# Strassen's identity for eight of the 22 gate and up tile pairs of each feed-forward block

**Profile.** How to read it: one execution, slowest core, us unless ns; L and a number is a source line. 1 busy time by engine, 2 the same in 40 slices (tenths; PEclk the granted TensorE clock), 3 DMA queues, 4 the chain that set the end, 5 groups by cost and what they waited for, 6 DMA issues and landing times.

```text
span 2028.5 us, 37353 instructions
## 1 busy us (share of the span) xinstructions
PE 2014.0 (99%) x15084; PEld 1927.0 (95%) x15084; DVE 697.2 (34%) x1093; ACT 747.9 (37%) x1210; POOL 997.4 (49%) x1257
## 2 busy tenths in 40 slices
PE   9999999999999999999999999999999999999998
PEld 8999999999899999999999999999998998888887
DVE  6222210378546222210062222103885462222102
ACT  5222222455556222232252222223555462232221
POOL 3544454475315544454374444544853155554542
PEclk9999999999999999999999999999999999999999
DMA  4322332222101322232122323321222013323321
GB/s 175 103 85 92 98 111 83 69 94 79 63 32 45 106 89 93 85 125 88 57 94 84 93 87 100 113 84 58 96 84 67 32 53 104 97 92 111 114 72 42
DMA packets 48415, 174.85 MB, mean 86 GB/s; under 512 B 5184, under 2 KB 9408, under 8 KB 48320
## 3 DMA queue, kind: packets, MB, share of 16 engines
q1 hardware_dynamic: 48176, 173.40, 26.1%
q10 hardware_dynamic: 144, 0.10, 0.0%
HBM read 171.38 MB, written 2.10 MB: 86 GB/s over the span
## 4 chain that ended last, share of the span: by engine, by line
PE 98%; DVE 1%; ACT 0%; DMA 0%; issue 0%; SPq 0%; DVEq 0%
PE ps L1588 97%; PE ps L1927 1%; DMA h<-in_x 0%; DVE osb L1535 0%; DVE xl L1545 0%; DVE tail_step L1205 0%; PE ps L1806 0%; ACT xh L778 0%; DVE probT L1503 0%; ACT prob L1061 0%; DVE small L1512 0%; DVE h L1210 0%; ACT tmp L1097 0%; ACT xh L1112 0%; DVE wlo L1239 0%
## 5 line engine op out<-in xcount | busy, mean ns | idle before, releaser
L683 POOL TENSOR_TENSOR wlo<-raw,whi 128x256 fp32r<-128x256 f32 (+2 forms) x1148 | 911.9, 826 | 787.4 <-ACT whi L748 787.4
L1588 PE MATMUL ps<-xh,whi 128*128 128x264 f32 (+2 forms) x3000 | 706.1, 298 | 3.2 <-DVE xl L1244 1.3
L1588 PE MATMUL ps<-xl,whi 128*128 128x264 f32 (+2 forms) x3000 | 703.0, 297 | 0.0
L1588 PE MATMUL ps<-xh,wlo 128*128 128x264 f32 (+2 forms) x3000 | 701.6, 297 | 0.0
L1588 PEld LDWEIGHTS ps<-xh,whi 128*128 128x128 f32 x3000 | 489.1, 188 | 21.0 <-DVE wlo L1239 2.3
L1588 PEld LDWEIGHTS ps<-xl,whi 128*128 128x128 f32 x3000 | 487.8, 188 | 14.8
L1588 PEld LDWEIGHTS ps<-xh,wlo 128*128 128x128 f32 x3000 | 487.5, 188 | 14.0
L748 ACT ACTIVATE whi<-raw 128x1024 fp32r<-128x1024 f32 (+2 forms) x289 | 321.4, 1114 | 152.5 <-PE ps L1588 152.4
L1588 PE MATMUL ps<-hidh,whi 128*128 128x264 f32 (+2 forms) x1276 | 313.6, 296 | 0.0
L1588 PE MATMUL ps<-hidh,wlo 128*128 128x264 f32 (+2 forms) x1276 | 312.3, 295 | 0.0
L1588 PE MATMUL ps<-hidl,whi 128*128 128x264 f32 (+2 forms) x1276 | 312.3, 295 | 0.0
(11 more groups left out here) (192 smaller groups left out, 1685.9 us busy)
## 6 DMA issues: line engine op xcount, KB each, us to landing
raw<-in_ffn_up SPq DMA_DIRECT2D x88, 512.0 KB, 3.5
raw<-in_ffn_down SPq DMA_DIRECT2D x64, 704.0 KB, 4.1
raw<-in_ffn_gate SPq DMA_DIRECT2D x87, 512.0 KB, 3.5
raw<-in_w_in SPq DMA_DIRECT2D x28, 512.0 KB, 3.5
raw<-in_w_out SPq DMA_DIRECT2D x16, 512.0 KB, 3.5
raw<-in_w_q SPq DMA_DIRECT2D x8, 384.0 KB, 3.3
out_t<-h SPq DMA_DIRECT2D x16, 128.0 KB, 1.7
h<-in_x SPq DMA_DIRECT2D x2, 528.0 KB, 5.1
```

Of the source, the lines that this page charges most:

```text
L683: ins = nc.gpsimd.tensor_tensor(w_lo(n)[:, at], raw[:, r, at], w_hi(n)[:, at].bitcast(F32), ALU.subtract)
L1588: return nc.tensor.matmul(o, w, x, start=start, stop=stop)
```

**Timings so far.**

| | before |
|---|---|
| time, median of 3 runs (lowest to highest) | 2030.43 us (2030.22 to 2030.52) |
| the profiled execution's own time | 2030.33 us |
| its span in the trace | 2028.5 us |
| TensorE matmul busy | 2014.0 us, 99% of the span |
| GpSimd busy | 997.4 us, 49% |
| ScalarE busy | 747.9 us, 37% |
| VectorE busy | 697.2 us, 34% |
| DMA, mean over the span | 86 GB/s |
| granted TensorE clock | 0.999 |

**Computes.**

```python
def swiglu(u, w_gate, w_up, w_down):
    return (jax.nn.silu(u @ w_gate) * (u @ w_up)) @ w_down
...
    for l in range(DEPTH):
        f = swiglu(rms_norm(h, ffn1_pre_g[l]), ffn1_w_gate[l], ffn1_w_up[l], ffn1_w_down[l])
        h = h + 0.5 * rms_norm(f, ffn1_post_g[l])
...
        f = swiglu(rms_norm(h, ffn2_pre_g[l]), ffn2_w_gate[l], ffn2_w_up[l], ffn2_w_down[l])
        h = h + 0.5 * rms_norm(f, ffn2_post_g[l])
```

**Patch.** For eight of the 22 pairs, the gate and the up tile, cut into upper and lower halves of the inner dimension, and the two halves of the tokens are taken as two matrices of 2x2 blocks. Seven block products take the place of eight, so 84 matmuls the place of 96. The sums that the identity needs are made on the chip: four sums of token blocks once in each feed-forward block (`t_sums`, `t_low`), four sums of weight blocks for each such pair (`sums`), in tiles that take slots of the ring as loaded tiles do, their low halves on VectorE (`low`), and seven additions of products, on VectorE, and one copy, on ScalarE (`strassen_sums`, `part_copy`). Such a pair takes four slots of the ring and three units of PSUM in place of two and two. The loops of four engines over the tiles are unrolled, and the waits are counted anew.

```diff
+STRASSEN = (4, 5, 7, 8, 10, 11, 12, 13)
+KH = DC // 2
+T_SUMS = 4
...
+            if m in STRASSEN:
+                TILES_OF[b, m] = (n, n + 1, n + 2, n + 3)
+                for i, kind in enumerate(("gate", "s13", "s2up", "s4")):
+                    KIND[n + i] = kind
+                    STRASSEN_N[n + i] = (len(KIND) - 1) // 4
+                tiles += [DC, DC, DC, KH]
...
+        def raw_reusable(eng, n):
+
+            if n >= RING:
+                wait_lo(eng, n - RING)
+                if KIND.get(n - RING) in ("gate", "s2up"):
+                    eng.wait_ge(w_sums, 3 * STRASSEN_N[n - RING] + 3)
...
-                            load(s0 + 2 * m, a[name + "_gate"][l, j * 2 + m], j * 4)
-                            load(s0 + 2 * m + 1, a[name + "_up"][l, j * 2 + m], j * 4)
-                    with sp.Fori(0, DC // 2) as j:
-                        for m in range(2):
-                            for q in range(2):
-                                load(s0 + 2 * FC + 2 * m + q, a[name + "_down"][l, j * 2 + m, q], j * 4)
+                    for m in range(2 if b == 0 else 0, FC):
+                        n = TILES_OF[b, m]
+                        load(n[0], a[name + "_gate"][l, m])
+                        load(n[2 if m in STRASSEN else 1], a[name + "_up"][l, m])
...
+                    if KIND.get(n) in ("s13", "s2up", "s4"):
+                        act.wait_ge(w_sums, 3 * STRASSEN_N[n] + ("s13", "s2up", "s4").index(KIND[n]) + 1)
+                    else:
+                        act.wait_ge(raw_full[r], 16 * LOADED_N[n])
...
+                sum_inputs(0)
+                for m in range(FC):
+                    n = TILES_OF[b, m]
+                    if m in STRASSEN:
+                        part_copy(m)
+                        for i in range(3):
+                            hi(n[i] + RING)
+                        silu(m)
+                        hi(n[3] + RING)
+                        hid_hi(m)
+                        continue
+                    silu(m)
...
+                        dve.wait_ge(part_added, 6 * STRASSEN_N[TILES_OF[b, m][0]] + 6)
+                    else:
...
+                def t_sums(k):
+
+                    dve.wait_ge(t_in_ready, KH * F + k + 1)
+                    dve.wait_ge(t_lo_ready, KH * F + k)
+                    (a0, nt), (a1, _) = span(trim, 0), span(trim, 1)
+                    b11, b12 = t_in[:, 0, a0:a0 + nt], t_in[:, 0, a1:a1 + nt]
+                    b21, b22 = t_in[:, 1, a0:a0 + nt], t_in[:, 1, a1:a1 + nt]
+                    t1, t2, t3, t4 = [t_sum[:, i, 0:nt] for i in range(T_SUMS)]
+                    chain.link(nc.vector.tensor_tensor(t1, b12, b11, ALU.subtract))
+                    nc.vector.tensor_tensor(t3, b22, b12, ALU.subtract)
+                    chain.link(nc.vector.tensor_tensor(t2, b22, t1, ALU.subtract))
+                    nc.vector.tensor_tensor(t4, b21, t2, ALU.subtract).then_inc(t_sum_ready, 1)
+
+                def t_low(k):
...
+                def sums(n):
+
+                    kind = KIND.get(n)
+                    if kind is None or kind == "gate":
+                        return
+                    r, q, c = n % RING, STRASSEN_N[n], KH * P
+                    left, right = slice(0, c), slice(c, 2 * c)
+                    if kind == "s13":
+                        raw_reusable(dve, n)
+                        dve.wait_ge(raw_full[(n - 1) % RING], 16 * LOADED_N[n - 1])
+                        dve.wait_ge(raw_full[(n + 1) % RING], 16 * LOADED_N[n + 1])
+                        gate_w, up_w = raw[:, (n - 1) % RING, :], raw[:, (n + 1) % RING, :]
+                        nc.vector.tensor_tensor(raw[:, r, left], up_w[:, left], up_w[:, right], ALU.add)
+                        ins = nc.vector.tensor_tensor(raw[:, r, right], gate_w[:, left], up_w[:, left], ALU.subtract)
+                    elif kind == "s2up":
+                        dve.wait_ge(w_sums, 3 * q + 1)
+                        ins = nc.vector.tensor_tensor(raw[:, r, left], raw[:, (n - 1) % RING, left],
+                                                      raw[:, (n - 2) % RING, left], ALU.subtract)
+                    else:
+                        raw_reusable(dve, n)
+                        dve.wait_ge(w_sums, 3 * q + 2)
+                        ins = nc.vector.tensor_tensor(raw[:, r, left], raw[:, (n - 3) % RING, right],
+                                                      raw[:, (n - 1) % RING, left], ALU.subtract)
+                    ins.then_inc(w_sums, 1)
+
+                def low(n):
+                    if n in LO_DVE:
+                        dve.wait_ge(hi_ready, n + 1)
+                        k = tiles[n] * P
...
+                def strassen_sums(m, part):
+
+                    n, z = TILES_OF[b, m], FIRST_U[b, m]
+                    q = STRASSEN_N[n[0]]
+                    x, y = half(tmp[4], trim, 0), half(tmp[4], trim, 1)
+                    c11, c12 = bank(GATE_U[b, m], trim, 0), bank(GATE_U[b, m], trim, 1)
+                    c21, c22 = bank(UP_U[b, m], trim, 0), bank(UP_U[b, m], trim, 1)
+                    if part == 0:
+                        dve.wait_ge(part_copied, q + 1)
+                        dve.wait_ge(slots_used, slot_used(n[0]))
+                        nc.vector.tensor_tensor(c11, x, c11, ALU.add).then_inc(part_added, 1)
+                    elif part == 1:
+                        dve.wait_ge(part_added, 6 * q + 1)
+                        dve.wait_ge(part_mm, 2 * q + 2)
+                        nc.vector.tensor_tensor(x, x, bank(z, trim, 1), ALU.add).then_inc(part_added, 1)
+                        dve.wait_ge(part_added, 6 * q + 2)
+                        dve.wait_ge(slots_used, slot_used(n[1]))
+                        nc.vector.tensor_tensor(y, x, bank(z, trim, 0), ALU.add).then_inc(psum_free[pair_of(z)], 1)
+                        dve.wait_ge(psum_free[pair_of(z)], read_out(z))
+                        nc.vector.tensor_tensor(x, x, c22, ALU.add).then_inc(part_added, 1)
+                        dve.wait_ge(part_added, 6 * q + 3)
+                        nc.vector.tensor_tensor(c22, y, c22, ALU.add).then_inc(part_added, 1)
+                    elif part == 2:
+                        dve.wait_ge(slots_used, slot_used(n[2]))
+                        nc.vector.tensor_tensor(c21, y, c21, ALU.add).then_inc(part_added, 1)
+                    else:
+                        dve.wait_ge(slots_used, slot_used(n[3]))
+                        nc.vector.tensor_tensor(c12, x, c12, ALU.add).then_inc(part_added, 1)
...
+                for m in range(FC):
+                    n = TILES_OF[b, m]
+                    nxt = [i + RING for i in n]
+                    sums(nxt[0])
+                    if m in STRASSEN:
+                        strassen_sums(m, 0)
+                        sums(nxt[1])
+                        low(nxt[0])
+                        sums(nxt[2])
+                        low(nxt[1])
+                        strassen_sums(m, 1)
+                        strassen_sums(m, 2)
+                        low(nxt[2])
+                        strassen_sums(m, 3)
+                        gate(m)
+                        up(m)
+                        sums(nxt[3])
+                        hid(m)
+                        low(nxt[3])
+                        hid_lo(m)
+                        continue
+                    gate(m)
...
+                        t_sums(2)
+                    sums(nxt[1])
+                    low(nxt[0])
+                    up(m)
+                    hid(m)
+                    if m == 2:
...
+            def strassen(b, m, trim, following):
+
+                n, z, ug, uu = TILES_OF[b, m], FIRST_U[b, m], GATE_U[b, m], UP_U[b, m]
+                q = STRASSEN_N[n[0]]
+                (a0, nt), (a1, _) = span(trim, 0), span(trim, 1)
+
+                def part(slot, right, operand, o, lead=None):
+                    for k in range(KH):
+                        if lead is not None and k == KH - 1:
+                            unit_free(lead)
+                        c = ((KH if right else 0) + k) * P
+                        wh, wl = w_hi(slot)[:, c:c + P], w_lo(slot)[:, c:c + P]
+                        xhk, xlk = operand(k)
+                        mm(o, wh, xhk, k == 0, False)
+                        mm(o, wh, xlk, False, False)
+                        ins = mm(o, wl, xhk, False, k == KH - 1)
+                    return ins
+
+                def tokens(upper, at):
+                    return lambda k: (xh[:, k + upper * KH, at:at + nt], xl[:, k + upper * KH, at:at + nt])
+
+                def sums(i):
+                    return lambda k: (t_hi[:, k, i, 0:nt], t_lo[:, k, i, 0:nt])
+
+                slot_in(n[0])
+                part(n[0], False, tokens(0, a0), bank(z, trim, 0), ug).then_inc(part_mm, 1)
+                part(n[0], True, tokens(1, a0), bank(ug, trim, 0), uu).then_inc(slots_used, 1)
+                slot_in(n[1])
```

(188 more changed lines are left out.)

52 lines of the change are left out of this document (24 added, 28 removed).

**After the run.** Change in run time: +3.5%.

| | before | after |
|---|---|---|
| time, median of 4 runs (lowest to highest) | 2030.33 us (2030.2 to 2030.52) | 2101.3 us (2099.71 to 2102.78) |
| ratio to before, 95% interval | | 1.0349 (1.0333 to 1.0366) |
| span of the profiled execution | 2028.5 us | 2101.0 us |
| mean granted TensorE clock | 0.999 | 0.987 |

The changed kernel is 71 us slower. The page of after: span, then busy us and share of the span of TensorE and VectorE.

The account below looks back on a forecast made before the run. The prediction took TensorE to bound the feed-forward blocks, with VectorE's serial chain adding waits where Strassen pairs follow each other: 2030 + 56 of waits - 43 saved = 2043 us, between 2005 and 2064.

Parts of the forecast that it names:

- the saving: Feed-forward blocks: 84 matmuls take 10.2 us, 1.45 us less a pair, 1.0 in the last block; TensorE loses 43 us.
- the 10.9 of the prediction: Last block: 48 wide matmuls, at 227 ns for one of 512 columns, take 10.9 us before the change.
- the cycle of a run: Where three Strassen pairs follow each other: serial order of loads, sums, rounding, low halves and product sums, about 15 us.
- The waits at pairs 12 and 13: TensorE waits there for the PSUM unit that the cycle frees, 4.9 us each.
- the stretch from the last product sum to the end of the last weight sum: In a run, the next gate tile's load waits for that weight sum, about 2.5 us after the products are summed.
- 14 us of waits a block: TensorE's waits at pairs 12 and 13 and for late gate tiles after runs; 56 us in all, against 43 saved.
- a gate tile that comes late: After every run, the next gate tile late by load, rounding and four GpSimd pieces: about 1.4 us, three times a block.
- Each weight sum: On VectorE, about 0.69 us for 512 columns, from two measured points; a Strassen pair's weight sums take 2.8 us.
- The prediction's strongest case for a faster kernel: Loads land while VectorE works on the pair ahead; most of the saving stays, near 1995 us; chance of faster 0.28.

**Why the prediction was right on the direction and wrong on the size.**

The time before was 2030 us, the prediction 2043 us with a range of 2005 to 2064, and the measured time 2101 us, 1.0349 of before (1.0333 to 1.0366).

**The main cause.** Where Strassen pairs follow each other (4 and 5, 7 and 8, 10 to 13; called a run here), TensorE runs at the pace of a serial chain through VectorE's weight sums and the two loads that wait for them: 15.6 us a pair in place of its own 10.2 us, and of 11.7 us for the plain product. With the weight sums and the waits for them left out the kernel took 2018.8 us, so the chain through them costs 82.5 us, more than the whole loss of 71. With four such pairs a block and none next to another it took 2011.2 us, faster than before, and every one of those pairs took its 9.9 to 10.2 us. The identity itself pays; the runs of it do not.

**Right: the saving.** A pair of 84 matmuls was put at 10.2 us and 43 us in all. Undisturbed pairs take 10.2 us (9.9 in the last block); by the distances from matmul to matmul the 32 pairs save 47 us. In the last block a plain pair of 48 matmuls of 512 columns took 11.1 us and not the 10.9 of the prediction, which had read 227 ns for one from a count that holds matmuls begun before the stretch; 11.1 us is 232 ns each.

**Right: the cycle of a run.** The prediction put it at about 15 us, made of the last weight sum of one pair, two loads of the next, first sums, rounding, low halves, product sums and the PSUM unit that is freed at their end. The chain of waits shows this very order, at 15.6 us. The waits at pairs 12 and 13 were put at 4.9 us each; the two together lost 42 us in four blocks, 5.8 and 4.7 us each. When the last weight sum alone was made earlier in VectorE's order, the cycle fell to 13.3 us and the kernel to 2069.1 us. Two things in it were not as put. The parts were off both ways, so that the total came out near partly by luck: the two first sums took 2.3 us where 1.4 had been put, the stretch from the last product sum to the end of the last weight sum 2.0 us where 2.5 had been put. And TensorE did not spend it in one wait for the PSUM unit, which was never longer than 1.8 us; the rest lay at the next pair's gate tile (10 us in the four blocks, at pairs 12 and 13), at the third unit of PSUM that a Strassen pair takes, at ScalarE's copy and in a lower clock.

**The step that failed: 14 us of waits a block.** It was about 30. The prediction let the chain hold TensorE only at pairs 12 and 13, put 1.4 us behind each run for a gate tile that comes late (its load, rounding and GpSimd's low half end after TensorE is ready for it), and put nothing at the first two pairs of a run. Against an undisturbed pair, the pairs of the changed kernel lost 119 us in four blocks, where 56 had been put; 119 less the saving of 47 is 72 us, and the spans differ by 72.5. By place:

| pairs | put in the sum, us in four blocks | measured |
|---|---|---|
| 12 and 13, with the late gate tile behind the run | 39 + 6 | 42 |
| 5 and 8, with the late gate tiles behind them | 11 | 26 |
| 11 | 0 | 20 |
| 4, the first of a block | 0 | 24 |
| 2 and 3, in the first block | 0 | 4 |
| all others | 0 | 3 |

- *Pairs 5, 8 and 11, the second of each run.* The prediction put no wait for the PSUM unit here. TensorE waited for it 24 times, six times a block and up to 1.8 us each, so at these pairs too. Each weight sum had been put at 0.69 us; three of the four took 0.94 to 1.20 on the mean, so the four made 3.9 us a pair and not 2.8, and VectorE came later to the result that frees the unit. In pair 10 of the second block VectorE went from the first of these sums (L1451, L1452, L1455) over a low half (L1468) to a product sum (L1485) without a pause of 0.1 us:

```profile
787.96 0.83 DVE L1451 TENSOR_TENSOR raw<-raw 128x512 f32<-128x512 f32 x1
788.71 1.22 DVE L1452 TENSOR_TENSOR raw<-raw 128x512 f32<-128x512 f32 x1
789.97 1.11 DVE L1455 TENSOR_TENSOR raw<-raw 128x512 f32<-128x512 f32 x1
791.12 1.64 DVE L1468 TENSOR_TENSOR wlo<-raw,whi 128x1024 fp32r<-128x1024 f32 x1
792.68 0.42 DVE L1485 TENSOR_TENSOR tmp<-tmp,ps 128x264 f32<-128x264 f32 x1
```

  That is 4.7 us for three sums and a low half, where 3.3 had been put, and TensorE then waited 1.8 us at pair 11 for the unit, 0.7 for the copy and 1.4 for pair 12's gate tile. With the weight sums left out the pairs 5, 8 and 11 took 10.3 to 11.0 us. How much of their loss comes from the longer sums alone was not run. The term that had been put behind the runs was too large: the late gate tiles there cost 2 to 4 us in all and not 17.
- *Pair 4.* The four token sums and their halves are part of the change, but the sum had no term for them, and the prediction gave no reason. They stand in pairs 0 to 3, in VectorE's one order with the first weight sums, and by the trace VectorE reached pair 4 late: in the second block it took up pair 3's up result at 711.0 us, 5.7 us after TensorE had gone on to pair 4. TensorE lost 5.9 us there: 2.8 us of it is one wait for ScalarE's copy, which stands behind a rounding that waits for VectorE. With the weight sums left out this pair still took 12.7 to 15.1 us, 17 of its 24 us of loss. With the first Strassen pair at place 6 that pair took 10.2 us (9.9 in the last block). That the token sums alone make this backlog is read from the order in the trace; a kernel without them was not run.
- *The clock.* The sum had no term for it. The mean granted clock fell from 0.999 to 0.987, and 0.012 of 2101 us is some 25 us lost to matmuls at half speed; it is part of the 119. It goes with the waits: with pairs spaced and hardly any waits it was 0.998. Stretches of the changed kernel, busy us of TensorE, weight loads, VectorE, ScalarE and GpSimd, then the granted clock:

```profile
758.00:760.00 2.00, 1.32 (x11) 1.10 (x10) 1.97 (x4) 0.00 (x0) 0.00 (x0) 1.00 0.00 0
760.00:762.00 2.00, 0.92 (x7) 0.92 (x8) 1.97 (x4) 0.65 (x1) 0.00 (x0) 1.00 0.00 0
762.00:764.00 2.00, 2.00 (x11) 1.77 (x9) 1.86 (x4) 1.49 (x3) 0.00 (x0) 0.52 0.37 55
...
766.00:768.00 2.00, 2.00 (x19) 2.00 (x18) 0.13 (x1) 1.79 (x2) 0.91 (x2) 1.00 0.90 344
```

TensorE waits 1.8 us for VectorE across the first two stretches, and in the third the clock stands at half, the lower of its two levels (1.2 of 2.4 GHz): two Strassen matmuls start 0.22 us apart in place of 0.12. The Trainium skill, "TensorE: Matmul & The Clock Gate", section "HAM oscillation — how this bites in real kernels", tells of a kernel in which each wait for a DMA between groups of matmuls throttles the clock, so that the next group starts cold; the trace agrees here, for a wait for VectorE, with 0.52 after the wait and 1.00 before it. Not every such wait is followed by the lower clock. After the one at pair 11, of 1.8 us too, it stayed at 1.00:

```profile
795.00:797.00 2.00, 0.35 (x3) 0.14 (x2) 1.97 (x4) 0.00 (x0) 0.00 (x0) 1.00 0.00 0
797.00:799.00 2.00, 1.89 (x15) 1.88 (x15) 1.89 (x4) 1.29 (x3) 0.00 (x0) 1.00 0.00 0
```

**The other way it might have ended.** The prediction's strongest case for a faster kernel, about 1995 us, was that the loads land while VectorE still works on the pair ahead. With the last weight sum made earlier they did, and the kernel was still at 2069.1 us: 13.3 us of VectorE's own work a pair remained, so that the second and later pairs of the runs still lost 54 us, and pair 4 lost 29.

**What to carry to other kernels.**

An engine that is a third busy on average can still set the pace: add up what it must do for one step of the pipeline, in its own order, with the loads and buffers that wait for it, and compare that with the step of the engine that is to gain. Where the work of a step exceeds it, spread such steps: four spaced pairs a block gained 19 us where eight in runs lost 71. How many more could be spread over the 22 pairs before VectorE falls behind was not run. A wait that is moved without shortening the chain behind it can show at the next place for the same time: with ScalarE's copy made earlier the first Strassen pair of a block became 9 us shorter in the four blocks and the second 9 us longer.

**What the runs showed of the hardware.**

In this kernel VectorE and GpSimd slowed each other when both read two operands from SBUF. Four low-half pieces of GpSimd and the weight sums of VectorE at the same time, in the changed kernel (start us, us):

```profile
803.15 4.15 POOL L747 TENSOR_TENSOR wlo<-raw,whi 128x256 fp32r<-128x256 f32 x4 [11.46 <-ACT whi L799]
```

In the kernel before, with VectorE idle but for the last 0.3 us:

```profile
154.60 2.81 POOL L683 TENSOR_TENSOR wlo<-raw,whi 128x256 fp32r<-128x256 f32 x4 [4.00 <-ACT whi L748]
```

VectorE in the changed kernel, at the time of the first line:

```profile
804.35 1.22 DVE L1452 TENSOR_TENSOR raw<-raw 128x512 f32<-128x512 f32 x1
805.60 1.11 DVE L1455 TENSOR_TENSOR raw<-raw 128x512 f32<-128x512 f32 x1
```

The four pieces take 4.15 us in place of 2.81, 1.5 times as long. The sums take 1.22 and 1.11 us. Over the whole execution, the sum L1455 took 686 ns on the mean of the 13 times when GpSimd stood still, 1109 ns on the 13 when GpSimd worked through all of it, and 1111 ns on the six when it worked through half. The sum L1452 took 679 ns the one time that GpSimd stood still, and 1221 ns on the mean beside it; the sum L1460, made with GpSimd still all 32 times, took 682 ns. So one weight sum met its estimate of 0.69 us, and three did not. The product sum L1485, which has one operand in PSUM, took 417 ns with GpSimd still and 429 ns beside it.

The Trainium skill, "SBUF — State Buffer", section "Who interferes with whom", states that a VectorE instruction with two SBUF inputs contends with a GpSimd instruction that reads SBUF, and that one with at most one SBUF input, outside the modes that use both ports, does not. The trace agrees on which instructions are hit; the sums became 1.6 to 1.8 times as long. No run moved GpSimd's work out of the way, so what this contention costs the kernel is not known.
